# Shifted copies of u made on VectorE in SBUF, and the last tile's residual kept on chip, in a decoder block on eight cores

**Profiler page.** One profiled execution on the slowest core, in us unless ns is written; L12 is line 12 of the kernel. 1 busy time (PEld: TensorE's weight loads), 2 busy tenths in 40 slices (PEclk: granted clock), 3 DMA queues, 4 the chain that ended last, 5 costly groups with the idle time before them and its releaser, 6 DMA issues.

```text
span 1695.2 us, 24030 instructions; the slowest of 8 cores (1667.8 to 1695.2 us)
## 1 busy us (share of the span) xinstructions
PE 1426.8 (84%) x8390; PEld 667.8 (39%) x8390; DVE 772.9 (46%) x1004; ACT 597.5 (35%) x958; POOL 255.2 (15%) x175
## 2 busy tenths in 40 slices
PE   1887898989875669799976848998999999999984
PEld 0343444545543334334332413443444444444431
DVE  4145547788777524132311412554434334334436
ACT  1555555767673424131312304544211111110142
POOL 1253435352325410000000100000000000000000
PEclk9999999999997689999896969999999999999997
DMA  9511211120009159646495792000422222121013
GB/s 173 151 50 39 78 63 59 38 63 38 14 20 176 46 125 180 162 104 173 99 186 139 171 176 100 1 0 1 75 31 45 39 37 38 19 38 20 1 50 149
DMA packets 103429, 134.26 MB, mean 79 GB/s; under 512 B 10128, under 2 KB 72720, under 8 KB 101648
## 3 DMA queue, kind: packets, MB, share of 16 engines
q1 hardware_dynamic: 56784, 93.35, 19.7%
q0 software_dynamic: 46528, 39.36, 16.6%
HBM read 141.04 MB, written 31.00 MB: 101 GB/s over the span
## 4 chain that ended last, share of the span: by engine, by line
PE 57%; DMA 13%; DVE 11%; issue 8%; ACT 8%; SPq 3%; DVEq 0%; POOL 0%; ACTq 0%; POOLq 0%
PE PS L71 57%; DMA xr_s<-sb_xp 6%; DMA u_s<-sb_RA 4%; SPq L95 3%; ACT L77 2%; DVE sb_R L86 2%; DVE sb_Sst L80 1%; DVE sb_RX L80 1%; DMA sb_RA<-xT_prev 1%; ACT sb_R L77 1%; DMA sb_xp<-xT_own 1%; DMA sb_flag<-flag 1%; ACT sb_RB L77 1%; DVE sb_RA L86 1%; DVE sb_t L80 1%
## 5 line engine op out<-in xcount | busy, mean ns | idle before, releaser
L71 PE MATMUL PS<-sb_R 128*128 128x512 bf16 (+3 forms) x2192 | 457.3, 362 | 48.2 <-DVE sb_R L86 17.5
L71 PEld LDWEIGHTS PS<-sb_R 128*128 128x128 bf16 x2192 | 195.8, 100 | 280.8 <-issue 90.6
L77 ACT ACTIVATE sb_sg<-PS 128x512 bf16<-128x512 f32 x88 | 52.5, 597 | 367.5 <-PE PS L71 364.5
L71 PE MATMUL PS<-sb_RA 128*128 128x512 bf16 x592 | 147.6, 387 | 34.5 <-DVE sb_RA L86 15.8
L71 PE MATMUL PS<-sb_aT,sb_R 128*128 128x512 bf16 x704 | 163.7, 390 | 14.2 <-DVE sb_x_res L80 7.1
L80 DVE TENSOR_TENSOR sb_aT<-PS,sb_sg 128x512 bf16<-128x512 f32 x88 | 60.8, 691 | 236.7 <-PE PS L71 230.5
L71 PE MATMUL PS<-sb_R,sb_Wob 128*128 128x512 bf16 x512 | 116.3, 383 | 0.0
L71 PEld LDWEIGHTS PS<-sb_aT,sb_R 128*128 128x128 bf16 x704 | 70.1, 100 | 102.7 <-issue 28.6
L71 PE MATMUL PS<-sb_R,sb_RA 128*128 128x512 bf16 x480 | 107.6, 383 | 3.1 <-DVE sb_R L86 3.1
L77 ACT ACT_TABLE_LOAD x69 | 88.5, 1283 | 40.6 <-DMA sb_flag<-flag 25.1
L80 POOL TENSOR_TENSOR sb_xw<-sb_xdt,sb_ex 128x1024 bf16<-128x1024 bf16 x31 | 67.3, 2170 | 204.2 <-DVE sb_xdt L80 204.2
(11 more groups left out here) (151 smaller groups left out, 1833.2 us busy)
## 6 DMA issues: line engine op xcount, KB each, us to landing
sb_RA<-u_s SPq DMA_DIRECT2D x128, 135.0 KB, 4.2
sb_RA<-xT_prev SPq DMA_DIRECT2D x8, 1024.0 KB, 7.1
sb_RA<-xT_own SPq DMA_DIRECT2D x8, 1024.0 KB, 6.0
sb_xp<-xT_own SPq DMA_DIRECT2D x32, 256.0 KB, 3.2
xr_s<-sb_xp SPq DMA_DIRECT2D x32, 256.0 KB, 3.5
hT_s<-sb_R SPq DMA_DIRECT2D x5, 1024.0 KB, 10.0
yT_s<-sb_ynT SPq DMA_DIRECT2D x16, 256.0 KB, 2.0
sb_R<-hT_s SPq DMA_DIRECT2D x4, 1024.0 KB, 8.5
```

Of the source, the lines that this page charges most:

```text
L71: return Quiet() if self.e is None else self.e.matmul(out=out, lhsT=lhsT, rhs=rhs, start=start, stop=stop)
L77: return Quiet() if self.e is None else self.e.activation(**kw)
```

**Old kernel.**

| | before |
|---|---|
| median of 3 runs | 1685.71 us |
| profiled execution, its own time | 1696.77 us |
| its span on the slowest core (core 4) | 1695.2 us |
| spans of the 8 cores | 1667.8 to 1695.2 us |
| TensorE busy | 1426.8 us (84%) |
| VectorE busy | 772.9 us (46%) |
| ScalarE busy | 597.5 us (35%) |
| mean granted TensorE clock, core 4 | 0.928 |

**Task.**

```python
    for i in range(DEPTH):
        h = rmsnorm(x, norm_mix_g[i])
        proj = h @ w_in[i]
        z, xbc, dt_raw, glu = jnp.split(proj, [Z_END, XBC_END, DT_END], axis=-1)
...
        a, g = jnp.split(glu, 2, axis=-1)
        u = a * jax.nn.sigmoid(g)
        u = causal_depthwise_conv(u, cf_conv_w[i], cf_conv_b[i])
        u = jax.nn.silu(layernorm(u, cf_ln_g[i], cf_ln_b[i]))

        x = x + jnp.concatenate([y, u], axis=-1) @ w_out[i]

        q = (rmsnorm(x, norm_xattn_g[i]) @ w_q[i]).reshape(Bsz, S, X_HEADS, X_HEAD_DIM)
        kv = rmsnorm(mem, norm_mem_g[i]) @ w_kv[i]
        k, v = jnp.split(kv, 2, axis=-1)
...
        x = x + o @ w_o[i]

        hf = rmsnorm(x, norm_ffn_g[i])
        x = x + (jax.nn.silu(hf @ w_gate[i]) * (hf @ w_up[i])) @ w_down[i]
    return rmsnorm(x, norm_final_g)
```

**Change tried.** It has three parts. In tiles 1 to 3 VectorE copies each pair of channel blocks of u, from three buffers of two blocks, to the four shifted places in u4 (16 copies per pair); the last 31 positions of the tile before are moved inside u4 ("history"). u of tile 0 still goes through DRAM. The GLU of the 32 positions ahead of tile 0, which was one small unit per channel block, becomes one unit for all eight, with its values copied by VectorE. The residual of tile 3 is loaded into its place for attention, added there and not stored; attention and the feed-forward take tile 3 first (TILE), the value projection stands after the last output projection, the first half of the output projections of tile 3 (the part that needs y only) after the keys, and some loads (mem, residual of tile 0, w_o) move.

```diff
-    u4 = RA[:, 0:17280].rearrange("p (c g n) -> p c g n", c=8, g=4)
-    us = [RA[:, 17280 + 512 * i:17792 + 512 * i] for i in range(4)]
+    u4 = RA[:, 0:17408].rearrange("p (c g n) -> p c g n", c=8, g=4)
+    usp = [RA[:, 17408 + 1024 * i:18432 + 1024 * i].rearrange("p (c n) -> p c n", c=2) for i in range(3)]
+    us = [usp[i // 2][:, i % 2, :] for i in range(6)]
+
+    uh = R2[:, 8192:8480].rearrange("p (c n) -> p c n", c=8)
...
-    rst_of = {("xa", 0): RX[:, 0, :], ("xa", 1): RX[:, 1, :], ("xa", 2): RS[:, 0, :], ("xa", 3): RS[:, 1, :]}
-    rst_before = {("ff", 0): ("xa", 0), ("ff", 1): ("xa", 1), ("ff", 2): ("ff", 0), ("ff", 3): ("ff", 1)}
+    rst_of = {("xa", 1): RX[:, 0, :], ("xa", 2): RX[:, 1, :], ("xa", 3): RS[:, 0, :], ("xa", 0): RS[:, 1, :]}
+    rst_before = {("ff", 0): ("xa", 1), ("ff", 1): ("xa", 2), ("ff", 2): ("ff", 0), ("ff", 3): ("ff", 1)}
     rst_before.update({("out", 0): ("ff", 2), ("out", 1): ("ff", 3), ("out", 2): ("out", 0), ("out", 3): ("out", 1)})
...
+
+    TILE = (3, 0, 1, 2)
+    ROLE = (1, 2, 3, 0)
...
-                pe_glu(pe, -1, c)
-                pe_glu(pe, 0, c)
+                if c == "halo":
+                    pe_halo(pe)
+                else:
+                    pe_glu(pe, 0, c)
...
+    def pe_halo(pe):
+
+        pe.wait_ge(*l_hh.at(1))
+        for half, (base, loads, freed) in enumerate(((D, l_wgl, s_sgm), (0, l_wa, s_u))):
+            b = dr.next("halo", half)
+            pe.wait_ge(*banks.take(b, freed, 0, "halo"))
+            for c in range(8):
+                pe.wait_ge(*loads[c // 2].at())
+                for kc in range(8):
+                    ins = pe.matmul(pb(b)[:, c * 36:(c + 1) * 36], Wag[:, kc, base + c * 128:base + (c + 1) * 128], hh[:, kc, :], c + kc == 0, c * kc == 49)
+            ins.then_inc(*(s_ga if half else s_gg).inc(0, "halo"))
...
-            pe.wait_ge(*l_u4[c].at("u", m, 3))
+            if m:
+                pe.wait_ge(*s_u.at(m, "copied", c // 2))
+            else:
+                pe.wait_ge(*l_u4[c].at("u", 3))
+                pe.wait_ge(*s_u.at(0, "halo copied"))
...
                 pe.matmul(o, Wob[:, kc, cols], yTt[:, :, kc, :], kc == 0, False)
+
+        def out_u(m, oc):
+            b = gl.at("o", m, oc)
+            cols = slice(oc * 128, (oc + 1) * 128)
             for kc in range(8):
                 pe.wait_ge(*s_un.at(m, kc))
                 ins = pe.matmul(pb(b), Wob[:, 8 + kc, cols], unT[:, kc, :], False, kc == 7)
             ins.then_inc(*s_om.inc(m, oc))
 
+        def value(mc, hf):
+            b = gl.next("v", mc, hf)
...
+            pe_norm_sum(pe, ("xa", ROLE[m]), oc, cvsq[oc % 2][:], s_xsq, MT)
 
         for m in range(4):
             for c in range(8):
                 for c in range(8):
                     pe_glu(pe, m + 1, c)
             else:
+
                 pe_keys(pe)
+                for oc in range(4):
+                    out_y(3, oc)
             for oc in range(8):
-                out(m, oc)
+                if m < 3 or oc >= 4:
+                    out_y(m, oc)
+                out_u(m, oc)
                 if oc >= 2:
                     x_sum(m, oc - 2)
+        for hf in range(2):
+            for mc in range(2):
+                value(mc, hf)
+                if hf == 0:
+                    x_sum(3, 6 + mc)
         for c in range(8):
             pe_q(pe, 0, c)
-            if c < 2:
-                x_sum(3, 6 + c)
+
+    def x_piece(m, oc):
+
...
     def pe_norm_sum(pe, key, c, src, sig_sq, n):
 
         b = norm_bank(key)
         if c == 0:
             pe.wait_ge(*banks.take(b, s_nln, *key))
-        pe.wait_ge(*sig_sq.at(key[1], c))
...
         b = dn.next("q", m, c)
         pe.wait_ge(*l_wq[c // 4].at())
-        pe.wait_ge(*s_mul.at("xa", m, 7))
         pe.wait_ge(*banks.take(b, s_q, m, c))
         for kc in range(8):
+            pe.wait_ge(*s_mul.at("xa", m, kc))
             ins = pe.matmul(pb(b), wq[:, kc, c * 128:(c + 1) * 128], hx[m][:, kc, :], kc == 0, kc == 7)
...
 
+        def v_copy(mc, hf):
+            act.wait_ge(*s_vmm.at(mc, hf))
+            act.activation(out=V[:, mc, hf * 512:(hf + 1) * 512], in_=pb(gl.at("v", mc, hf)), func=AF.Copy).then_inc(*s_V.inc(mc, hf))
...
             for oc in range(8):
                 x_square(m, oc)
+        v_copy(0, 0)
+        act_norm(act, ("xa", 0), MT)
+        v_copy(1, 0)
+        v_copy(0, 1)
+        v_copy(1, 1)
         for c in range(8):
             act_q(act, 0, c)
...
+                    dve_glu(dve, 0, c)
+
+    def dve_halo(dve):
+
+        i = u_seq[0, "halo"]
+        dve.wait_ge(*s_sgm.at(0, "halo"))
+        dve.wait_ge(*s_ga.at(0, "halo"))
+        dve.scalar_tensor_tensor(out=uh.rearrange("p c n -> p (c n)"), in0=sgm[i % 2][:, 0:288], scalar=1.0, in1=pb(dr.at("halo", 1))[:, 0:288], op0=ALU.add, op1=ALU.mult).then_inc(*s_u.inc(0, "halo"))
+        dve.wait_ge(*s_u.at(0, "halo"))
+        dve.wait_ge(*s_conv.at(7, 11))
+        for gr in range(4):
+            for sh in range(4):
+                ins = dve.tensor_copy(out=u4[32 * sh:32 * sh + 32, :, gr, 0:32], in_=uh[32 * gr:32 * gr + 32, :, 1 + sh:33 + sh])
+        ins.then_inc(*s_u.inc(0, "halo copied"))
 
     def dve_glu(dve, m, c):
 
-        i = u_seq[m, c]
-        n = MT if m >= 0 else 32
         dve.wait_ge(*s_sgm.at(m, c))
         dve.wait_ge(*s_ga.at(m, c))
-        if i >= 4:
-            dve.wait_ge(*t_us[i % 4].at("u", i - 4))
-        else:
-            dve.wait_ge(*s_conv.at(7, 11))
-        dve.scalar_tensor_tensor(out=us[i % 4][:, 0:n], in0=sgm[i % 2][:, 0:n], scalar=1.0, in1=pb(glu_ring(m).at("a", m, c))[:, 0:n], op0=ALU.add, op1=ALU.mult).then_inc(*s_u.inc(m, c))
+        if m == 0:
+            if us_before(c) is not None:
+                dve.wait_ge(*t_us[us_slot(c)].at("u", us_before(c)))
+            else:
+                dve.wait_ge(*s_conv.at(7, 11))
+        elif c >= 6:
+            dve.wait_ge(*s_u.at(m, "copied", 0))
+        elif m > 1:
+            dve.wait_ge(*s_u.at(m - 1, "copied", 3))
+        elif c < 4:
+            dve.wait_ge(*t_us[c].at("u", max(k for k in range(8) if us_slot(k) == c)))
+        dve.scalar_tensor_tensor(out=us[c % 6 if m else us_slot(c)], in0=sgm[u_seq[m, c] % 2], scalar=1.0, in1=pb(glu_ring(m).at("a", m, c)), op0=ALU.add, op1=ALU.mult).then_inc(*s_u.inc(m, c))
+
+    def dve_history(dve, m):
+
+        dve.wait_ge(*s_cmm.at(m - 1, 7))
+        for sh in range(4):
+            ins = dve.tensor_copy(out=u4[32 * sh:32 * sh + 32, :, :, 0:31 - sh], in_=u4[32 * sh:32 * sh + 32, :, :, MT:MT + 31 - sh])
+        ins.then_inc(*s_u.inc(m, "history"))
+
+    def dve_copies(dve, m, p, groups_of):
+
+        dve.wait_ge(*s_u.at(m, 2 * p + 1))
+        dve.wait_ge(*s_u.at(m, "history"))
+        for gr in groups_of:
+            for sh in range(4):
+                ins = dve.tensor_copy(out=u4[32 * sh:32 * sh + 32, 2 * p:2 * p + 2, gr, 31 - sh:543 - sh], in_=usp[p % 3][32 * gr:32 * gr + 32, :, :])
+        if groups_of[-1] == 3:
+            ins.then_inc(*s_u.inc(m, "copied", p))
 
     def dve_cf(dve):
...
+            dve.tensor_tensor(out=x_piece(m, oc), in0=x_piece(m, oc), in1=pb(gl.at("o", m, oc)), op=ALU.add).then_inc(*s_fx.inc(m, oc))
 
         for m in range(4):
...
                 square(m, c)
             moments(m)
             ln_sub(m, 0)
+            if m < 3:
+                dve_history(dve, m + 1)
             for c in range(8):
                 if c < 7:
                     ln_sub(m, c + 1)
                 if m < 3:
                     dve_glu(dve, m + 1, c)
                 ln_mul(m, c)
+                if m < 3 and c >= 2:
+
+                    dve_copies(dve, m + 1, (c - 2) // 2 if c < 6 else 2, (0, 1) if c % 2 == 0 else (2, 3))
             for oc in range(8):
                 out(m, oc)
-                if m == 3:
-                    dve_norm(dve, 0, oc)
+                if m < 3 and 1 <= oc < 3:
+                    dve_copies(dve, m + 1, 3, (0, 1) if oc == 1 else (2, 3))
+        for c in range(8):
+            dve_norm(dve, 0, c)
 
     def dve_mul(dve, key, c, dst, src, gain, n):
...
         for q in range(2):
             pool.dma_start(out=wo[:, :, q * 512:(q + 1) * 512], in_=w_o_v[:, :, q * 512:(q + 1) * 512]).then_inc(*l_wo[q].dma())
+        pool.wait_ge(*s_t1.at(2, 7, 0))
+        pool.wait_ge(*s_qmm.at(0, 7))
         ffn_weights(pool, 0)
 
     def pool_xa(pool):
...
-    def sp_load_u(sp, m, c):
-
-        if m:
-            sp.wait_ge(*s_cmm.at(m - 1, c))
-        else:
-            sp.wait_ge(*s_conv.at(7, 11))
-            sp.wait_ge(*s_hT.at(7, 7))
-            sp.wait_ge(*t_us[u_seq[-1, c] % 4].at("u", u_seq[-1, c]))
-        sp.wait_ge(*t_us[u_seq[m, c] % 4].at("u", u_seq[m, c]))
+    def sp_store_u(sp, c):
+        sp.wait_ge(*s_u.at(0, c))
...
-            sp.dma_start(out=u4[32 * sh:32 * sh + 32, c, :, :], in_=src).then_inc(*l_u4[c].dma("u", m, sh))
+            src = u_d[c][:, 1 + sh:MT].rearrange("(g i) n -> i g n", i=32)
```

(151 more changed lines are left out.)

7 lines of the change are left out of this document (2 added, 5 removed).

**After the run.** New time over old: 1.0078, so slower.

The changed kernel takes 1705.08 us (median of 18 runs, 1691.42 to 1711.45), the kernel before beside it 1690.84 us. The ratio is 1.0078, with a 95% interval of 1.0048 to 1.0108: slower by 0.8%, where 43 us less were forecast. The ratio leaves out five of the 18 executions of the kernel before (1767 to 1882 us, the chip's slow state), which its median of 1690.84 us counts: the other 13 have a median of 1687.74 us. The profiled execution took 1711.02 us, with a span of 1708.6 us on its slowest core, core 5.

The account below looks back on a forecast made before the run. TensorE sets the pace when fed but idles 81 of 410 us (640 to 1050 us); turns, passage into attention and clock give about 55 us, less 12 for copies: net 43, so 1643 us, range 1612 to 1676.

Parts of the forecast that it names:

- the three turns between tiles: TensorE idle time from tile to tile: about 10, 7 and 26 us, of which 10, 7 and 5 were to be won.
- the copies: VectorE's shifted copies of u: 0.4 us each, 26 us per tile, mostly hidden; 4 us charged per tile, 12 in all.
- the passage into attention: TensorE idle from the last tile into attention: 35 us falling to about 8, a gain of 27 us.
- the granted clock: The clock granted to TensorE falls in each pause, so fewer pauses give a few us (6 of the 43).
- what it called neutral: The joined halo unit, GLU of the 32 positions ahead of tile 0: about no gain or loss.
- six steps of 5.3 us where TensorE needs 3.5: VectorE's steps with copies in each tile against TensorE's need; mostly hidden under GLU and output matmuls.
- The freed queue: Sync queue without u of tiles 1 to 3 reaches residual stores sooner; first two turns' idle time nearly vanishes, third gives 5 us.

**Why the prediction was wrong.**

**The outcome.** The changed kernel is slower by 0.8% (1705.08 us against 1690.84 us, ratio 1.0048 to 1.0108) and in a later measurement by 0.5% (1692.01 us). By stretches (medians of the cores) the prediction had 10 us less for the three turns between tiles, its 22 us of idle time less 12 us for the copies; they took 14.0 us more. It had 27 us less for the passage into attention, which took 3.4 us more; the last 6 of its 43 us were for the granted clock. Only what it called neutral or left out was shorter, by 11.7 us. The main cause is two new waits, VectorE's copies ahead of TensorE's work and GpSimd's drain ahead of attention. Undoing both gives back 42 us, 2.5% of the time, net of what the old path of u costs: with u of tiles 1 to 3 put back through DRAM and the three first feed-forward loads issued behind the barrier, and all else as changed, the kernel took 1650.08 us, 0.9796 of the kernel before on that chip, where the changed kernel had 1692.01 us and 1.0050.

**The wait that was not seen: GpSimd's drain at the barrier.** The prediction said that the passage from the last tile into attention would fall by 27 us, and priced no cost there. The loads of w_gate, w_up and w_down stand at the end of part 2 in both kernels, ahead of the barrier to attention; the diff makes them wait for the first query projection (`s_qmm.at(0, 7)`), which runs last before the barrier. The barrier counts GpSimd's drain, which ended 22.7 us after the last issue, when the last load had landed (22.1 us). TensorE waited 25.3 us. Before, the same loads were issued at about 943 us on core 0, and the last had landed at about 987 us, some 20 us before the barrier opened. With these three loads alone put behind the barrier the kernel took 1669.25 us (0.9905 of before), and the passage fell from 97.4 us to 73.6 us. From 94.0 us before that is a gain of 20 us, of the 27 forecast: the gain that the prediction saw is there, hidden behind one wait, though no run takes its parts one by one. The failing step was to put the passage at 8 us of idle time with nothing for the moved loads, without asking which wait stands behind them.

**The term that was mis-sized: the copies.** The prediction took 0.4 us for a copy and charged 4 us of stall per tile. The copy took 0.424 us. The Trainium skill, VectorE: DVE Perf Modes, section "The perf-mode tier table", gives 693 ns for a bf16 copy of 2048 elements from SBUF to SBUF in its fourfold mode; that the 1024 elements here took 424 ns on half the data agrees with a mode of that kind and a fixed part per instruction (256 elements took 220 ns). So the size of the copy was right, and the stall was not. The prediction's own figures, six steps of 5.3 us where TensorE needs 3.5, leave 11 us per tile; it took most of that as hidden under the GLU and output matmuls and kept 4. With half of the copies left out (the convolution then reads old values in part) the three periods from tile to tile fell by 12.4, 10.4 and 5.9 us, and the time to 1663.86 us. The error is in the overlap: VectorE's loop of eight LayerNorm steps needs about 42 us with the copies (from 640 to 682 us on core 0, a step with eight copies taking 5.3 to 5.4 us), while TensorE, from the same start, had only 136 matmuls that did not need the loop's end, the GLU of the next tile and the first half of one output projection: an estimated 28 us at its 48 matmuls in 10 us. That leaves 13 us, where 4 were charged and half of the copies alone measured up to 12. The copies stand between the LayerNorm steps, so each of them also delays the normalised values that the output projections wait for.

**The freed queue.** The prediction expected 10, 7 and 5 us from the turns between tiles once u had left the queue. With half of the copies out, where u's traffic of these tiles is off the queue and most of the stall is gone, the periods are shorter than before by 8.7, -0.2 and 6.2 us, 15 in all and not 22. Even that is mostly not the queue's. With u put back through DRAM in the changed kernel the periods are 83.9, 81.6 and 108.8 us; beside it the kernel with half of the copies has 82.8, 82.5 and 99.5 us. So u's leaving the queue is worth some 9 us at the third turn and about nothing at the first two (half of the copies is still in these figures). The 7.6 us that the first turn gains even with u in DRAM come from something that all the changed kernels share. Which part it is stays open; one candidate is that the loads of w_out, which share the DMA engines with u there, start 11 us earlier (at 613.3 us and not 624.3 on core 2), and a store of u then took a median of 3.4 us and not 4.4. At the second turn the mistake was to count idle time on the profiled core, the slowest: its period was 88 us, the median core's 82.3 us, and there was little to gain.

**What was called neutral, and what was left out.** The prediction put the GLU of the 32 positions ahead of the first tile, joined in one unit, at about nothing. The time to the first LayerNorm fell from 646.9 us to 638.4 us, and stayed at 637 to 638 us in every experiment, which all have this unit. On core 0 TensorE's waits for `sb_RA`, where the u values go, fell from 18.8 us to 2.9 us between 500 and 650 us, while those for the gate values rose from 5.6 us to 11.0 us. The diff has another part there that neither the text on the change nor the prediction names: in the barriers the sync engine no longer drains (`if e.name != "sp"`). Before, TensorE waited for just that drain at the barrier behind the scan; changed, its wait there is short (core 0, first before, then changed):

```profile
PE PS L71 <- SPq L98: 5.8, 1, 5.8
```

```profile
PE PS L71 <- ACTq L98: 1.8, 1, 1.8
```

No run tried either part alone, so their shares are argued and not shown. Attention was 3.2 us shorter in every changed kernel as well, and no run says why.

**The granted clock.** In 11 of the 18 first runs the slowest core took 1699 us or more, with a mean granted clock of 0.923 or less, and its neighbour in the pair (0 and 1, 2 and 3, and so on) had 0.927 or less. In the other seven the kernel took 1691.4 to 1695.2 us. In the profiled execution, which is one of the eleven, cores 4 and 5 were granted 0.81, between the two levels of 1.2 and 2.4 GHz, in 11 and 12 of the 15 ten-microsecond windows between 700 and 850 us, and less in the others; core 0, and core 6 of the same die as cores 4 and 5, had 1.00 in 11 of the 15. That cost some 16 us over the first two turns (102 us each against 92 to 95). The seven executions without it are 0.25% above the kernel before, the eleven with it 1.1%, and both together give the 0.8%; the later measurement puts the loss without it at 0.5%. The row is one of these windows of core 5:

```profile
760.00:770.00 10.00, 10.00 (x40) 4.16 (x39) 9.75 (x22) 2.60 (x4) 0.00 (x0) 0.81 0.00 0
```

TensorE got through 40 matmuls in 10 us there where core 0's 1.00 lets 48 pass. In the later measurement the same kernel did not show it in five executions, and no variant did, at three or four executions each. Whether the kernel, the chip or both bring it about stays open.

**What to carry to other kernels.**

Before a load is moved, ask what waits for the engine that issues it, and not only who reads the data: here a drain in a barrier turned a load's landing time into a wait of TensorE. Work given to an idle engine is hidden only if it does not stand, in that engine's program order, ahead of what the bottleneck engine waits for; compare its whole loop with the bottleneck's work that is free of it, from the same start. Count idle time to be won on the median core, since the slowest core's stalls are partly its own. And credit a gain to one part of a change only against a kernel that has all the other parts: with half of the copies left out the first turn was 9 us shorter than before, but only 1 us shorter than with u in DRAM and all else as changed.

**What the runs showed of the hardware.**

GpSimd's drain ended when the loads that it had issued before had landed, 22.7 us after the last issue, against 22.1 us of landing time; on all eight cores it ended 0.5 to 0.6 us after the last landing. On cores 4 and 5 of one execution the granted clock did not rise above 0.81 from 700 to 850 us although TensorE was busy for 139.6 of these 150 us, while the other cores were mostly granted 1.00. A VectorE copy of 32 partitions by 1024 bf16 elements took 424 ns, and by the four places of the destination 417, 418, 428 and 431 ns, the odd ones (31 and 29) being the first and third; 256 elements took 220 ns.
